# Banded attention: heads in the order 0, 4, 1, 5, ..., and the scores of two units made in one step

### What is the reference?

```python
def swa_attention(q, k, v, pos, slopes, sinks):
    B, S = q.shape[:2]
    W = SWA_WINDOW          # 128
    nblk = S // W           # 4
    scale = 1.0 / math.sqrt(HEAD_DIM)      # 64
    ...
    kb, vb, pkb = band(k), band(v), band(pos)      # previous, own and next block
    qg = q.reshape(B, nblk, W, SWA_KV_HEADS, SWA_GROUP, HEAD_DIM)   # 2 key heads x 4
    s = jnp.einsum('bnqkgd,bnskd->bnkgqs', qg, kb).astype(jnp.float32) * scale
    ...
    s = s - slopes.reshape(SWA_KV_HEADS, SWA_GROUP)[:, :, None, None] * dist[:, :, None, None]
    ...
    m = jnp.maximum(jnp.max(s, axis=-1, keepdims=True), sink)
    e = jnp.exp(s - m)
    p = e / (jnp.sum(e, axis=-1, keepdims=True) + jnp.exp(sink - m))
    o = jnp.einsum('bnkgqs,bnskd->bnqkgd', p.astype(v.dtype), vb)
    return o.reshape(B, S, SWA_Q_HEADS * HEAD_DIM)
```

### What does the change do?

The units of a block come in the order 0, 4, 1, 5, 2, 6, 3, 7, and with `pair=2` the even steps make the scores of two units, the odd steps none. The turns, the products with the values, and the work of the other engines stay one unit a step; the other attentions keep `pair=1`.

```diff
@@ class Attend
-    def __init__(self, key, kind, units, lag, ready, l=0, which=0):
+    def __init__(self, key, kind, units, lag, ready, l=0, which=0, pair=1):
...
+        self.pair = pair
...
+    def scored(self, i):
+
+        return range(i, min(i + self.pair, len(self.units))) if i % self.pair == 0 else ()
@@ Schedule.attend
-            if i < n:
+            for e in a.scored(i):
                 for m in range(a.maps):
-                    self.take(("scores", a.key, i, m), a.scores_freed(i, m), range(3))
+                    self.take(("scores", a.key, e, m), a.scores_freed(e, m), range(3))
@@ the banded stage
-             for t in range(TB) for h in range(SWA_HEADS)]
-    s.attend(Attend(("swa_a", l), "swa", units, 2, ("left_v", (swa.key, len(SWA_FEATURES) - 1)), l), 14)
+             for t in range(TB) for j in range(SWA_HEADS // 2) for h in (j, j + 4)]
+    s.attend(Attend(("swa_a", l), "swa", units, 2, ("left_v", (swa.key, len(SWA_FEATURES) - 1)), l, pair=2), 14)
@@ tensor_program, attend
-        if i < n:
-            u = a.units[i]
+        for e in a.scored(i):
+            u = a.units[e]
             for m in range(a.maps):
-                bank = bank_free(("scores", a.key, i, m))
+                bank = bank_free(("scores", a.key, e, m))
...
-                mm.then_inc(pe.up(sig.scores, (a.key, i, m)), 1)
+                mm.then_inc(pe.up(sig.scores, (a.key, e, m)), 1)
```

### What did one profiled run look like?

How to read it: one execution, slowest core, us unless ns; L and a number is a source line. 1 busy time by engine, 2 the same in 40 slices (tenths; PEclk the granted TensorE clock), 3 DMA queues, 4 the chain that set the end, 5 groups by cost and what they waited for, 6 DMA issues and landing times.

```text
span 3253.5 us, 35390 instructions
## 1 busy us (share of the span) xinstructions
PE 3058.5 (94%) x14000; PEld 2470.9 (76%) x14000; DVE 1646.1 (51%) x2781; ACT 1254.6 (39%) x2072; POOL 128.4 (4%) x116
## 2 busy tenths in 40 slices
PE   7998999999989999899999898999999987999999
PEld 6766877788867778777888676777888875788887
DVE  6653465533456454646334577554534457554342
ACT  4555434322244454343222454433423333343141
POOL 1001000000010000000000100000000002000000
PEclk8988999999988799999999898999999987999999
DMA  3102321223221113212332132321233232123222
GB/s 123 33 26 77 115 68 52 91 97 97 91 71 46 36 46 110 84 52 78 97 97 97 58 104 72 108 87 39 91 103 94 94 105 85 39 78 104 97 92 84
DMA packets 78357, 261.99 MB, mean 81 GB/s; under 512 B 8944, under 2 KB 15472, under 8 KB 77552
## 3 DMA queue, kind: packets, MB, share of 16 engines
q1 hardware_dynamic: 77472, 258.25, 24.8%
q10 hardware_dynamic: 720, 1.48, 0.1%
HBM read 257.59 MB, written 2.10 MB: 80 GB/s over the span
## 4 chain that ended last, share of the span: by engine, by line
PE 81%; DVE 11%; ACT 4%; issue 2%; DMA 1%; POOL 0%; DVEq 0%; ACTq 0%; SPq 0%; POOLq 0%
PE bank L1033 21%; PE bank L1036 20%; PE bank L1034 20%; PE bank L1148 5%; PE bank L1164 4%; PE bank L1155 2%; DVE xT L1544 2%; PE bank L1028 2%; DVE w_lo L1505 2%; PE bank L1030 2%; PE bank L1029 2%; PE bank L1071 1%; PE bank L1057 1%; DVE in_lo L1533 1%; DVE wide L1541 1%
## 5 line engine op out<-in xcount | busy, mean ns | idle before, releaser
L1505 DVE TENSOR_TENSOR w_lo<-stage,w_hi 128x1024 fp32r<-128x1024 f32 (+3 forms) x480 | 579.2, 1214 | 977.9 <-ACT w_hi L1191 976.0
L1033 PE MATMUL bank<-in_hi,w_hi 128*128 128x512 f32 (+1 forms) x2400 | 942.6, 393 | 27.6 <-DVE w_lo L1505 11.0
L1036 PE MATMUL bank<-in_lo,w_hi 128*128 128x512 f32 (+1 forms) x2400 | 930.7, 388 | 20.7 <-DVE in_lo L1533 13.8
L1034 PE MATMUL bank<-in_hi,w_lo 128*128 128x512 f32 (+1 forms) x2400 | 927.6, 386 | 0.0
L1191 ACT ACTIVATE w_hi<-stage 128x1024 fp32r<-128x1024 f32 (+3 forms) x480 | 492.7, 1035 | 1007.7 <-PE bank L1036 938.7
L1033 PEld LDWEIGHTS bank<-in_hi,w_hi 128*128 128x128 f32 x2400 | 462.0, 193 | 126.0 <-issue 20.9
L1036 PEld LDWEIGHTS bank<-in_lo,w_hi 128*128 128x128 f32 x2400 | 459.5, 191 | 119.7 <-DVE in_lo L1533 22.9
L1034 PEld LDWEIGHTS bank<-in_hi,w_lo 128*128 128x128 f32 x2400 | 461.3, 192 | 91.9 <-issue 4.2
L1033 PE MATMUL bank<-h_hi,w_hi 128*128 128x512 f32 x864 | 340.8, 394 | 0.0
L1036 PE MATMUL bank<-h_lo,w_hi 128*128 128x512 f32 x864 | 339.8, 393 | 0.0
L1034 PE MATMUL bank<-h_hi,w_lo 128*128 128x512 f32 x864 | 337.7, 391 | 0.0
(11 more groups left out here) (261 smaller groups left out, 3141.6 us busy)
## 6 DMA issues: line engine op xcount, KB each, us to landing
stage<-weights_dram SPq DMA_DIRECT2D x446, 512.0 KB, 3.5
mem_stage<-memT_dram SPq DMA_DIRECT2D x48, 128.0 KB, 2.5
stage<-weights_dram SPq DMA_DIRECT2D x16, 256.0 KB, 2.5
stage<-weights_dram SPq DMA_DIRECT2D x10, 384.0 KB, 3.0
stage<-weights_dram SPq DMA_DIRECT2D x8, 416.0 KB, 3.1
xT<-xT_dram SPq DMA_DIRECT2D x4, 512.0 KB, 7.6
v_mem<-memT_dram SPq DMA_DIRECT2D x2, 1024.0 KB, 4.8
outT_dram<-xT SPq DMA_DIRECT2D x2, 1024.0 KB, 5.3
```

The source lines that it names most:

```text
L1033: pe.engine.matmul(out, hi[:, j, cols], src_hi[:, p.src0 + c, 0:p.width], start=first, stop=False)
L1034: pe.engine.matmul(out, lo[:, j, cols], src_hi[:, p.src0 + c, 0:p.width], start=False, stop=False)
L1036: mm = pe.engine.matmul(out, hi[:, j, cols], src_lo[:, p.src0 + c, 0:p.width], start=False, stop=last)
L1505: dve.engine.tensor_tensor(t.w_lo[:, r, 0:n], t.stage[:, s, 0:n], t.w_hi[:, r, 0:n].bitcast(F32), ALU.subtract).then_inc(dve.up(sig.w_lo, ...
```

### What were the times without the change?

| what | value |
|---|---|
| median of 3 runs | 3257.39 us (3257.23 to 3264.61) |
| the profiled execution's own time | 3254.77 us |
| its span | 3253.5 us |
| TensorE busy | 3058.5 us (94%) |
| VectorE busy | 1646.1 us (51%) |
| ScalarE busy | 1254.6 us (39%) |
| share of TensorE in the chain that ended last | 81% |
| of it by the score matmuls of all attentions (line 1148) | 5% |

### What happened to the run time?

Faster: a run takes 0.83% less time than it did.

The changed kernel took 3235.32 us (median of 4 runs, 3225.42 to 3237.89), the kernel before 3258.47 us beside it (4 runs, 3257.23 to 3264.61): 0.9917 of the time, with a 95% interval of 0.9902 to 0.9933. By the ratio that is 27 us, by the medians 23 us; I had forecast 14 us, and 25 us at the far end of my range.

What follows compares the result with a forecast made beforehand. The prediction took TensorE to bound the banded stage. Paired scores save 8.4 us a layer, 17 us in both, less 3 us for ScalarE and VectorE: 14 us, so 3243 us, range 3232 to 3256.

Steps and rivals of the forecast that it cites:

- a pair costs what one unit costs: Banded stage scores on TensorE: two heads' scores on different rows overlap, about 1.05 us for two passes of 512 columns.
- pairs save 8.4 us a layer at full clock: Banded stage: middle pairs save 6.7 us and a third of the outer pairs 1.7 us a layer.
- 3 us off both layers: Banded stages: deduction of 3 us because ScalarE and VectorE must do the same work in shorter time, TensorE sometimes waiting.
- half clock only adds a little more: Banded stage's half-clock scores: claimed to save more than at full clock, with no size given; ScalarE and VectorE take some back.
- The saving of 17 us over both layers: Both banded stages: 8.4 us a layer from paired scores, 17 us in all, 14 us after 3 us off.
- TensorE, with gaps, might stay at half clock to the stage's end: Banded stage rival: some 16 units lose about 0.9 us each in both layers, about 3275 us; slower given 0.08.

### Why the prediction had the direction right and the size wrong

**The main cause, in one place.** A unit of the banded stage is one head of one block of 128 tokens, 32 units a layer; a middle unit meets 384 keys, an outer one 256. The change makes the scores of heads h and h+4 side by side on TensorE's two halves of rows, so TensorE needs less time for them. At full clock (2.4 GHz) that is worth little. Most of the gain is that TensorE left half clock (1.2 GHz) sooner, in a stretch where it was the limit: its half-clock time inside the two stages fell from 30.7 and 41.0 us to 10.2 and 20.5 us, and the stages, from the first softmax to the first score of the next attention, from 82.22 and 86.16 us to 70.84 and 73.48 us, 24.1 us together. With 38 filler transposes in each stage in place of the pairing, which kept the clock at 2.4 GHz but for 3.4 us in the first layer, the unchanged order took 74.02 and 72.40 us in the stages, 22.0 us less than before, and the whole kernel 0.9928 of its time; pairing alone gives 0.9917. With the clock held in both, the second layer's stage took 72.40 us without pairs and 69.68 us with them. The two means repair the same loss and do not add up.

**That a pair costs what one unit costs: right.** The forecast drew it from two maps of another attention, on different rows, whose four passes took 1.13 us. Measured, the pair of 384 columns took 0.84 us, as one unit did. With both units on the same rows the four passes took 1.48 us, and the kernel lost most of the gain: 0.9977 of the time instead of 0.9917. So neither fewer steps with scores nor earlier scores explain most of it. The Trainium skill, page "TensorE: Matmul & The Clock Gate", section "Part 3: Packing small matmuls — row/col tiling", says that small matmuls placed on different row groups of the array run at the same time; the 0.84 us against 1.48 us agree.

**That pairs save 8.4 us a layer at full clock: wrong, 2.7 us.** This is the term that was mis-sized. It took the halved scores of the 8 middle pairs and a third of the 8 outer ones as time off the path, since TensorE was busy all of 20 us in a window at full clock. In the two kernels held at full clock, TensorE's busy time over the second layer's stage fell by 10.1 us (from 69.74 to 59.68 us), so its work did shrink by at least what was counted; the stage shrank by 2.7 us. The rest became waiting. In the chain of waits of the changed kernel 5.3 us from one softmax to the next run over a softmax, a weight split (0.96 us on ScalarE, 1.23 us on VectorE) and the rotation of keys, with TensorE nowhere in it. The forecast had taken 3 us off both layers for that; it is nearer 6 us a layer.

**That half clock only adds a little more: wrong, the clock is most of the gain.** The forecast said that scores at half clock would save more and gave this no number; that the stretch at half clock might get shorter was not in it at all. Between ScalarE's copies of the turned weights of units 5 and 12 the stage went from 23.1 to 16.2 us in the first layer and from 27.0 to 16.2 us in the second, 17.7 us of the 24.1 us. Before, the mean granted clock there was 0.66 and 0.55 and TensorE was busy throughout; in the changed kernel it was 1.00. So no pair ran at half clock in that stretch, and cheaper scores at half clock are not what shortened it: unpaired, with the clock held by fillers, it took 16.7 us in both layers. The rows at hand showed what half clock cost: a middle unit's scores took 1.57 us there instead of 0.84 us, while VectorE was busy only 4.39 us of 10 and ScalarE 3.82 us.

**How the forecast came as near as it did: two errors that offset each other.** The saving of 17 us over both layers, 14 us after the waits, rested on pairs at full clock, which are worth 2.7 us in the layer where both clocks were held; the larger gain came from the clock, which had no term. That the direction was right owes more to this than to the sum.

**That TensorE, with gaps, might stay at half clock to the stage's end: it went the other way.** The forecast's rival, 3275 us, had the clock stay low because of the gaps. The half-clock time inside the stages fell from 30.7 and 41.0 us to 10.2 and 20.5 us, although TensorE was less busy. With the new order of heads alone, and with pairs on the same rows, it was 37.5 and 41.0 us in the profiled executions. The Trainium skill, same page, section "What's actually happening", says that the half rate is the default and that activity lifts it. The run with 38 transposes agrees: with TensorE given work while it waited, the clock stayed at 1.00 throughout the second layer's stage. A window of the kernel before, second layer, shows the other side, a clock that stayed low while TensorE's rows were busy 30.00 us of 30:

```profile
1110.00:1140.00 30.00, 30.00 (x99) 20.74 (x97) 11.63 (x39) 10.68 (x30) 0.00 (x0) 0.52 0.05 18
```

**What stays open.** Why the clock came back sooner with the pairs on different rows was not tried, nor what they would gain if it stayed low; no run held the clock low. An estimate for that from the 1.57 us of a unit: 3.5 pairs between units 5 and 12 would save 5.5 us at a constant half clock, half of the second layer's 10.8 us.

### What carries over to other kernels?

Before pricing work off TensorE, look at the granted clock of the stretch: where TensorE is busy throughout at half clock, a saving pays there and may bring the clock back, and where it is busy at full clock, the next engine's chain may stand close behind. Price both levels apart, and then ask what the stage would take if TensorE were free. If the clock is the trouble, some filler work for TensorE while it waits can do as much as a cleverer arrangement: here 38 transposes a stage brought 0.9928.

### What did the runs show of the hardware that was not expected?

TensorE sat at half clock for 30.7 and 41.0 us although, after the first units, its rows show it busy without a pause (30.00 us of 30). Twelve transposes in the idle time ahead of the stage's first turn did not prevent that (37.5 us at half clock); 38 over three steps did (3.4 us and none).

Four passes of 384 columns on the same 64 rows, one behind the other, took 1.48 us, less than twice the 0.84 us of two. An estimate from rows at full clock agrees: 0.63 us for two passes of 256 columns and 0.84 us for two of 384 leave about 0.21 us that does not grow with the columns, and paid once instead of twice this gives 1.47 us.
